# Casting a streamed matrix state to bf16 on GpSimd in place of ScalarE

## The chip, the cores and the metric

The kernel runs on the 8 cores of one Trainium2 chip, the same program on each, with no exchange between them. A core has TensorE (PE; weight loads are shown as PEld), VectorE (DVE), ScalarE (ACT), GpSimd (POOL), SyncE (SP) and 16 DMA engines. The metric is the device time in microseconds of the slowest core, as a median of runs.

## The reference, cut to what matters

One inference step of a decoder layer with three branches: causal pooling, an mLSTM matrix memory and cross-attention to memory tokens. It is computed for 4 prompts of 2048 tokens (D_MODEL 2048) and for 128 samples of 8 new tokens, each of which brings its own state. The part at hand is the matrix memory, of 4 heads and head dimension 512:

```python
s = jnp.einsum('bhtd,bhsd->bhts', q, k) * dw
num = jnp.einsum('bhts,bhsd->bhtd', s, v) + inter_w[..., None] * jnp.einsum('bhvk,bhtk->bhtv', C0, q)
den = jnp.sum(s, axis=-1) + inter_w * jnp.einsum('bhk,bhtk->bht', n0, q)
h = num / jnp.maximum(jnp.abs(den), jnp.exp(-m))[..., None]
C_new = decay[..., None, None] * C0 + jnp.einsum('bhs,bhsv,bhsk->bhvk', w, v, k)
```

For each sample and head a state C0 of 512x512 in f32 is read, used once against q, updated and written back. A core has 16 samples: 64 states of 1 MB in, 64 out.

## The kernel before

A core holds half of a prompt (1024 tokens, with the other half's first 1024 as history) and 16 samples (128 token rows). `schedule()` writes one order of steps, and every engine's program walks through that same list and does its part of each step. So each engine works in that order, and the engines meet at semaphores alone.

The stages are: normalisation and transposes, then the projections for the attention (`cq`, `kt`, `vm`, `cz`), then for each head the projections k, v, q, o and z as groups of 16 accumulating matmuls into one PSUM bank, then the pooling branch (`pv`, `pz`, `grp`), then branch projections with gates (`br`) and the output projection (`out`). `group()` in `schedule()` places work on the samples between these groups from a list of jobs, each with a gap in groups: for head h, `preA`, `preB`, `preC`, and then for each of 16 pieces `("cast", h, r, kc)` with a gap of 1.4 and `("unit", h, r, kc)` with a gap of 2.0. Unit u = 16h + 4r + kc holds 4 samples' slices, 128 partitions by 2048 elements.

What happens to unit u, by engine:

- SyncE (L1603) loads it from `sC` into `C0f[u % 3]`, f32, 1 MB. At the step `unit` of unit u it waits until VectorE has updated the unit, stores it to `Cs` (L1667), waits until the store of unit u-1 has landed, and issues the load of unit u+2 into that buffer.
- ScalarE (L998 to L1005) casts it to `C0b[u % 2]`, bf16, once it has landed (`s_c0l`) and once TensorE has finished with unit u-2 (`s_fnum`). Its done signal is `s_c0b`.
- TensorE at the step `unit` waits for `s_c0b`, does 4 matmuls on `C0b` into bank 7 (L777), and then 4 into other banks for the update (L783).
- VectorE multiplies `C0f` by the decay and adds the 4 banks (L1448), in place.

In a head the stretch with the z groups is recurrent: steps `kT`, `S`, `X`, `ym` for each of 8 chunks. ScalarE there copies kT (L979), scales the state for the next chunk into `Cb` (L990), evicts z (L849) and copies the transposed result (L844); VectorE forms PT, the result and the state `s_gbc` (L1401). In the last head the pooling branch's groups take the place of the next head's k groups, and VectorE adds shifted tiles for it (`pool`, L1207 and L1230), from SBUF to SBUF.

GpSimd computes nothing. It walks through the steps and issues the loads of the memory tokens (`kvl`) and the weight loads into `W`, which has 8 slots of 128x2048 in bf16 (its DMAs cast from f32); k, v, o and z take 4 slots at once. A load is issued at the first step at or after the last use of the slots by their former holder:

```python
while queue and max(wstep[k] for k in wbefore[queue[0]]) <= at:
    k = queue.pop(0)
    behind = max(wbefore[k], key=lambda o: wstep[o])
    pool.wait_ge(*full(wlast[behind]))
    w_load(k)
```

Of the kernel before, what the change touches and what calls it, by code (L numbers as in the profile page):

```python
# [178 lines left out]
def build():  # L179
# [27 lines left out]
    with ExitStack() as es:  # L207
        def sem(n):
            return es.enter_context(nc.semaphore(n))

        def sems(n, k):
            return [es.enter_context(nc.semaphore("%s%d" % (n, i))) for i in range(k)]
# [35 lines left out]
        def at_(n, off, s, d):  # L248
            size = int(np.prod(s[1:])) * (4 if d == F32 else 2)
            assert off % 32 == 0 and off + size <= ARENA, (n, off, size)  # L250
            return nc.alloc_sbuf_tensor_at("s_" + n, list(s), d, offset=base + off)
# [18 lines left out]
        C0f = [at_("C0f%d" % i, (61440, 69632, 113408)[i], [128, 4, 512], F32) for i in range(3)]  # L270
# [3 lines left out]
        C0b = [at_("C0b%d" % i, 83968 + 4096 * i, [128, 4, 512], BF16) for i in range(2)]  # L274
# [49 lines left out]
        s_c0l = sems("c0l", 3); s_c0s = sems("c0s", 3); s_c0b = sem("c0b"); s_fnum = sem("fnum")  # L324
# [9 lines left out]
        def full(key):  # L334
            return s_full[use[key][0]], use[key][1]
# [124 lines left out]
        with nc.Block() as block:  # L460
# [379 lines left out]
            def _(act):  # L840
                def copy_out(key, dst):
                    b = bank(key)
                    act.wait_ge(*full(key))
                    act.copy(out=dst, in_=psb[b][:, 0:dst.shape[-1]]).then_inc(s_drn[b], 1)  # L844
# [13 lines left out]
                for step in steps:  # L858
                    kind = step[0]
# [30 lines left out]
                    elif kind == "cz":  # L890
                        _, fb, tg = step
# [47 lines left out]
                    elif kind == "kp":  # L939
                        _, h, ch = step  # L940
# [3 lines left out]
                    elif kind == "vp":  # L944
                        _, h, ch = step
# [4 lines left out]
                    elif kind == "k":  # L950
                        _, h, i = step
# [3 lines left out]
                    elif kind == "o":  # L955
                        _, h, i = step
# [3 lines left out]
                    elif kind == "z":  # L960
                        _, h, i = step
# [6 lines left out]
                    elif kind == "fa":  # L968
                        _, h, kc = step
                        act.wait_ge(*drained(step))  # L970
                        act.activation(out=Cb[:, kc, :], in_=Cst[:, kc, :], func=AF.Copy, scale=dall[:, 8, h:h + 1]).then_inc(s_cb, 1)
                    elif kind == "fn":
                        h = step[1]
                        act.wait_ge(*drained(step))
                        act.activation(out=nb[:], in_=nst[:], func=AF.Copy, scale=dall[:, 8, h:h + 1]).then_inc(s_nb, 1)
                    elif kind == "kT":
                        _, h, i = step
# [5 lines left out]
                    elif kind == "X":  # L983
                        _, h, i = step
# [6 lines left out]
                    elif kind == "ym":  # L991
                        _, h, i = step
                        u = h * 8 + i
                        if u >= 2:
                            act.wait_ge(s_ym[u % 2], 16 * (u // 2))
                        copy_out(step, yf[u % 2][:])
                    elif kind == "cast":
                        _, h, r, kc = step  # L998
                        u = h * 16 + r * 4 + kc
                        act.wait_ge(s_c0l[u % 3], 16 * (u // 3 + 1))  # L1000
                        if u == 0:
                            act.wait_ge(*full(("sav", 1)))
                        elif u >= 2:
                            act.wait_ge(s_fnum, u - 1)
                        act.copy(out=C0b[u % 2][:], in_=C0f[u % 3][:]).then_inc(s_c0b, 1)  # L1005
                    elif kind == "post":
                        h = step[1]
                        if h:
# [2 lines left out]
                    elif kind == "pv":  # L1011
                        _, fb, tg = step
# [17 lines left out]
                    elif kind == "pz":  # L1030
                        _, fb, tg = step
# [4 lines left out]
                    elif kind == "br":  # L1036
                        _, fb, bi, tg = step
# [8 lines left out]
                    elif kind == "out":  # L1046
                        _, cb, i = step
# [480 lines left out]
            def _(pool):  # L1528
# [37 lines left out]
                for at, step in enumerate(steps):  # L1566
                    kind = step[0]
                    while queue and max(wstep[k] for k in wbefore[queue[0]]) <= at:
                        k = queue.pop(0)
                        behind = max(wbefore[k], key=lambda o: wstep[o])  # L1570
                        pool.wait_ge(*full(wlast[behind]))
                        w_load(k)
                    if kind == "kvl":
                        n = step[1]
                        if n == 0:
                            pool.wait_ge(s_hn, 19)
                            pool.wait_ge(s_sq, 19)
                            pool.wait_ge(s_qx, 5)
                        elif n == 8:
                            pool.wait_ge(*full(("av", 7, 1)))  # L1580
                            pool.wait_ge(s_yc, 16 * 8)
                        if 4 <= n < 8 or n >= 13:
                            pool.wait_ge(*kv_free(n))
                        kv_load(n)
                    elif step == ("o", 3, 0):
                        pool.wait_ge(*full(("fn", 3)))
                        pool.dma_start(out=wpg[:].rearrange("p g d -> p (g d)"), in_=wpg_d).then_inc(s_wpg, 16)
                    elif step == ("preC", 3):
                        pool.wait_ge(*full(("post", 2)))
                        pool.dma_start(out=hist[:].rearrange("p f j r -> p (f j r)"), in_=spT).then_inc(s_hist, 16)  # L1590
                    elif kind == "out" and step[1] == 3 and step[2] < 4:
                        i = step[2]
                        pool.wait_ge(s_yo[i], 16)
                        pool.dma_start(out=xr[i][0][0], in_=xm[(i + 5) * 128:(i + 6) * 128, :]).then_inc(s_xlate[i], 16)
# [240 lines left out]
```

## Time and profile before

| | |
|---|---|
| time, median of 3 runs | 2311.53 us (2309.92 to 2311.67) |
| the profiled execution | 2309.52 us |
| its span, slowest core (core 1) | 2307.8 us |
| spans of the cores | 2291.2 to 2307.8 us |
| mean granted TensorE clock | 0.979 to 0.983 |
| first and last cast of a state, core 1 | 545.6 and 1516.1 us |

The profile is of one execution, on its slowest core. Busy time is the union of an engine's instructions. A wait is an engine's idle time ahead of an instruction and is put down to what ended it. A time line row with "x4" merges four instructions. A clock of 1.0 is 2.4 GHz for TensorE.

### The profile page before, as it was taken

The numbers are of one execution on the slowest core, as the hardware profiler recorded it, in microseconds if no ns is written. First come the engines' busy times: TensorE is split into PE (matmuls) and PEld (weight loads), VectorE is DVE, ScalarE is ACT, GpSimd is POOL, SyncE is SP. The second block draws the span as 40 slices with busy tenths as digits, with TensorE's granted clock in tenths as the row PEclk, the third lists the DMA queues.
The fourth block names the chain that finished last, engine by engine and source line by source line (L and its number), as shares of the span: only waits on it lengthen the run. The fifth ranks groups of instructions, "written<-read, shape, count | busy, mean of one in ns | idle before, by whom it ended". The sixth has DMA issues, their size and how long they took to land.

```text
span 2307.8 us, 37029 instructions; the slowest of 8 cores (2291.2 to 2307.8 us)
## 1 busy us (share of the span) xinstructions
PE 2177.2 (94%) x13338; PEld 1162.5 (50%) x13338; DVE 797.5 (35%) x1575; ACT 613.9 (27%) x1004; POOL 119.7 (5%) x220
## 2 busy tenths in 40 slices
PE   4999999999989899899998988999999999999998
PEld 2666555544444444444444444456666666666543
DVE  3323412044243533425333356652222222222215
ACT  3354320143213432134321352321111111111122
POOL 0000010000000000000000000000000000000000
PEclk9999999999999999999999999999999999999999
DMA  9889758844778467783668768857343343433546
GB/s 255 227 182 184 155 127 146 140 87 145 240 208 218 114 197 225 197 215 84 220 182 225 161 179 222 245 157 182 60 71 68 67 72 61 77 60 65 141 97 237
DMA packets 84687, 357.24 MB, mean 155 GB/s; under 512 B 10258, under 2 KB 18194, under 8 KB 62866
## 3 DMA queue, kind: packets, MB, share of 16 engines
q0 software_dynamic: 39552, 139.64, 35.9%
q1 hardware_dynamic: 40066, 196.89, 24.7%
q10 hardware_dynamic: 4896, 18.35, 2.5%
q8 instruction: 114, 1.87, 0.3%
q14 instruction: 59, 0.48, 0.1%
HBM read 395.45 MB, written 95.29 MB: 213 GB/s over the span
## 4 chain that ended last, share of the span: by engine, by line
PE 80%; DMA 7%; DVE 5%; issue 4%; ACT 3%; DVEq 1%; SPq 0%; ACTq 0%; POOLq 0%
PE ps L484 76%; DMA s_C0f<-sC 4%; PE ps L491 1%; DMA s_W<-w_kv 1%; DMA s_xt<-xm 1%; DVE s_gbc L1401 1%; DVE s_sA L1207 1%; DVE s_C0f L1448 1%; ACT s_C0b L1005 1%; PE ps L783 1%; ACT s_Cb L990 1%; PE ps L650 1%; PE ps L777 1%; DMA Cs<-s_C0f 1%; ACT s_sqj L865 0%
## 5 line engine op out<-in xcount | busy, mean ns | idle before, releaser
L484 PE MATMUL ps<-s_hT,s_W 128*128 128x384 bf16 x4608 | 802.9, 331 | 14.9 <-DVE s_hT L1261 8.1
L484 PEld LDWEIGHTS ps<-s_hT,s_W 128*128 128x128 bf16 x4608 | 452.4, 99 | 324.3 <-issue 41.8
L484 PE MATMUL ps<-s_W,s_hT 128*128 128x512 bf16 x2304 | 525.3, 384 | 9.3 <-DVE s_by L1394 6.4
L484 PEld LDWEIGHTS ps<-s_W,s_hT 128*128 128x128 bf16 x2304 | 222.8, 99 | 280.4 <-issue 33.3
L1448 DVE SCALAR_TENSOR_TENSOR s_C0f<-s_C0f,s_dsall,ps 128x512 f32<-128x512 f32 x256 | 174.2, 743 | 233.3 <-PE ps L783 232.9
L484 PE MATMUL ps<-s_W,s_hp 128*128 128x512 bf16 x1024 | 225.6, 379 | 0.0
L849 ACT ACTIVATE s_bs<-ps 128x384 bf16<-128x384 f32 x144 | 70.6, 490 | 547.5 <-PE ps L484 547.5
L1496 DVE TENSOR_TENSOR s_bt<-ps,s_bs 128x384 f32<-128x384 f32 x96 | 53.6, 558 | 323.2 <-PE ps L484 323.2
L1005 ACT CAST s_C0b<-s_C0f 128x2048 bf16<-128x2048 f32 x64 | 121.1, 1893 | 159.3 <-DMA s_C0f<-sC 149.2
L484 PEld LDWEIGHTS ps<-s_W,s_hp 128*128 128x128 bf16 x1024 | 98.5, 98 | 118.5 <-issue 4.0
L1531 POOL DMA_DIRECT2D s_W<-w_in x112 | 62.8, 564 | 1629.8 <-PE ps L484 1532.5
L484 PE MATMUL ps<-s_yTm,s_W 128*128 128x384 bf16 x768 | 132.6, 326 | 0.0
L484 PE MATMUL ps<-s_W,s_MG 128*128 128x512 bf16 x576 | 124.5, 379 | 1.8 <-DVE s_MG L1503 1.8
L1071 DVE CAST s_R<-ps 128x512 bf16<-128x512 f32 (+2 forms) x80 | 46.8, 585 | 189.4 <-PE ps L484 189.4
L484 PEld LDWEIGHTS ps<-s_yTm,s_W 128*128 128x128 bf16 x768 | 75.1, 98 | 49.7
L484 PEld LDWEIGHTS ps<-s_W,s_MG 128*128 128x128 bf16 x576 | 56.3, 98 | 69.9 <-issue 2.1
L990 ACT ACTIVATE s_Cb<-s_gbc,s_dall 128x512 bf16<-128x512 f32 x112 | 75.6, 721 | 47.7 <-DVE s_gbc L1401 47.1
L1401 DVE SCALAR_TENSOR_TENSOR s_gbc<-s_gbc,s_dall,ps 128x512 f32<-128x512 f32 x128 | 86.9, 742 | 0.0
L1490 DVE TENSOR_TENSOR s_acc<-ps,s_bs 128x384 f32<-128x384 f32 x48 | 26.8, 558 | 148.7 <-PE ps L484 145.9
L484 PE MATMUL ps<-s_yTc,s_W 128*128 128x384 bf16 x384 | 70.2, 326 | 0.0
L484 PE MATMUL ps<-s_yTp,s_W 128*128 128x384 bf16 x384 | 70.2, 326 | 0.0
L849 ACT ACTIVATE s_R<-ps 128x512 bf16<-128x512 f32 x64 | 38.0, 595 | 112.5 <-PE ps L484 111.8
(237 smaller groups left out, 1466.3 us busy)
## 6 DMA issues: line engine op xcount, KB each, us to landing
s_C0f<-sC SPq DMA_DIRECT2D x64, 1024.0 KB, 9.6
Cs<-s_C0f SPq DMA_DIRECT2D x64, 1024.0 KB, 5.6
s_W<-w_in POOLq DMA_DIRECT2D x96, 512.0 KB, 8.1
s_W<-w_in POOLq DMA_DIRECT2D x16, 2048.0 KB, 21.3
s_hp<-hps ACTq DMA_DIRECT2D x32, 512.0 KB, 6.9
s_xt<-xm SPq DMA_DIRECT2D x9, 1024.0 KB, 16.3
s_xt<-xp SPq DMA_DIRECT2D x8, 1024.0 KB, 11.7
s_KV<-ckT POOLq DMA_DIRECT2D x16, 512.0 KB, 15.4
```

Source lines behind the costliest of these rows:

```text
L484: ins = pe.matmul(out, lhsT=lhs[n], rhs=rhs[n], start=(n == 0), stop=(n == len(lhs) - 1))
L491: ins = pe.transpose(out=out[0:a.shape[1], c:c + a.shape[0]], in_=a, identity=ident[0:a.shape[0], 0:a.shape[0]])
L650: ins = pe.matmul(ps[bk][32 * g:32 * g + 32, hh * 256:(hh + 1) * 256], lhsT=qx[:, k, j, :], rhs=KV[kv_place(n0_ + q)[0]][:, c0:c0 + 256], ...
L849: act.activation(out=dst, in_=ps[b][:] if src is None else src, func=func, scale=scale).then_inc(s_drn[b], 1)
L990: act.activation(out=Cb[:, kc, :], in_=Cst[:, kc, :], func=AF.Copy, scale=dall[:, 9 + i, h:h + 1]).then_inc(s_cb, 1)
L1005: act.copy(out=C0b[u % 2][:], in_=C0f[u % 3][:]).then_inc(s_c0b, 1)
L1071: dve.tensor_copy(out=dst, in_=ps[b][:] if src is None else src).then_inc(s_drn[b], 1)
L1401: dve.scalar_tensor_tensor(out=Cst[:, kc, :], in0=Cst[:, kc, :], scalar=dall[:, ch, h:h + 1], in1=ps[b][:], op0=ALU.mult, op1=ALU.add).the ...
L1448: dve.scalar_tensor_tensor(out=C0f[u % 3][:, g, :], in0=C0f[u % 3][:, g, :], scalar=dsall[:, 4 * g + r, h:h + 1], in1=ps[b][:], op0=ALU.mu ...
L1490: dve.tensor_tensor(out=at_acc[:], in0=ps[b][:, 0:TG], in1=bs[tg][:], op=ALU.mult).then_inc(s_drn[b], 1)
L1496: dve.tensor_tensor(out=bt2[q % 2][:], in0=ps[b][:, 0:TG], in1=bs[tg][:], op=ALU.mult).then_inc(s_drn[b], 1)
L1531: pool.dma_start(out=dst, in_=src).then_inc(s_W[wslot[k]], 16)
```

## The change

GpSimd does the 64 casts, at the same place in the order of steps and behind the same waits, and ScalarE does none. In GpSimd's program the weight loads that are due at a step come ahead of that step's cast.

```diff
@@ scalar
-                    elif kind == "cast":
-                        _, h, r, kc = step
-                        u = h * 16 + r * 4 + kc
-                        act.wait_ge(s_c0l[u % 3], 16 * (u // 3 + 1))
-                        if u == 0:
-                            act.wait_ge(*full(("sav", 1)))
-                        elif u >= 2:
-                            act.wait_ge(s_fnum, u - 1)
-                        act.copy(out=C0b[u % 2][:], in_=C0f[u % 3][:]).then_inc(s_c0b, 1)
@@ gpsimd
                         pool.wait_ge(*full(wlast[behind]))
                         w_load(k)
-                    if kind == "kvl":
+                    if kind == "cast":
+                        _, h, r, kc = step
+                        u = h * 16 + r * 4 + kc
+                        pool.wait_ge(s_c0l[u % 3], 16 * (u // 3 + 1))
+                        if u == 0:
+                            pool.wait_ge(*full(("sav", 1)))
+                        elif u >= 2:
+                            pool.wait_ge(s_fnum, u - 1)
+                        pool.tensor_copy(out=C0b[u % 2][:], in_=C0f[u % 3][:]).then_inc(s_c0b, 1)
+                    elif kind == "kvl":
```

## Rows read from the trace of the kernel before

**Rows 1.** The page's head and first section: busy us, share of span, instructions.

```profile
span 2307.8 us, 37029 instructions; the slowest of 8 cores (2291.2 to 2307.8 us)
...
PE 2177.2 (94%) x13338; PEld 1162.5 (50%) x13338; DVE 797.5 (35%) x1575; ACT 613.9 (27%) x1004; POOL 119.7 (5%) x220
```

**Rows 2.** The page's chain that ended last, shares of the span by line.

```profile
PE ps L484 76%; DMA s_C0f<-sC 4%; PE ps L491 1%; DMA s_W<-w_kv 1%; DMA s_xt<-xm 1%; DVE s_gbc L1401 1%; DVE s_sA L1207 1%; DVE s_C0f L1448 1%; ACT s_C0b L1005 1%; PE ps L783 1%; ACT s_Cb L990 1%; PE ps L650 1%; PE ps L777 1%; DMA Cs<-s_C0f 1%; ACT s_sqj L865 0%
```

**Rows 3.** Waits, whole run: engine, line, waited for; us, times, longest us.

```profile
ACT s_C0b L1005 <- DMA s_C0f<-sC: 149.2, 19, 19.7
...
PE ps L777 <- ACT s_C0b L1005: 32.9, 7, 6.6
```

**Rows 4.** Time line around unit 44: start, us, engine, line, instruction, count, idle before.

```profile
1220.30 1.90 ACT L1005 CAST s_C0b<-s_C0f 128x2048 bf16<-128x2048 f32 x1 [14.36 <-DMA s_C0f<-sC]
...
1222.08 0.49 SPq L1603 DMA_DIRECT2D s_C0f<-sC  x1
...
1229.18 0.40 PE L777 MATMUL ps<-s_C0b,s_qm 128*32 128x512 bf16 x4
...
1241.94 1.90 ACT L1005 CAST s_C0b<-s_C0f 128x2048 bf16<-128x2048 f32 x1 [19.74 <-DMA s_C0f<-sC]
...
1244.09 0.62 PE L777 MATMUL ps<-s_C0b,s_qm 128*32 128x512 bf16 x4 [6.28 <-ACT s_C0b L1005]
```

**Rows 5.** The page's costliest groups: busy us, mean ns, idle before.

```profile
L1448 DVE SCALAR_TENSOR_TENSOR s_C0f<-s_C0f,s_dsall,ps 128x512 f32<-128x512 f32 x256 | 174.2, 743 | 233.3 <-PE ps L783 232.9
...
L1005 ACT CAST s_C0b<-s_C0f 128x2048 bf16<-128x2048 f32 x64 | 121.1, 1893 | 159.3 <-DMA s_C0f<-sC 149.2
```

**Rows 6.** Waits of TensorE, whole run.

```profile
PE ps L484 <- DVE s_C0f L1448: 6.9, 8, 4.4
...
PE ps L484 <- ACT s_kT L979: 2.6, 2, 1.6
PE ps L765 <- ACT s_kT L979: 2.2, 1, 2.2
```

**Rows 7.** Chain in order of time, 540 to 1532 us: start, us, what.

```profile
748.10 1.88 ACT s_C0b L1005
...
1352.16 1.66 ACT s_C0b L1005
```

**Rows 8.** Time line of TensorE at units 54 and 55.

```profile
1422.91 0.62 PE L777 MATMUL ps<-s_C0b,s_qm 128*32 128x512 bf16 x4 [4.50 <-ACT s_C0b L1005]
...
1434.85 0.40 PE L777 MATMUL ps<-s_C0b,s_qm 128*32 128x512 bf16 x4 [3.30 <-ACT s_C0b L1005]
```

**Rows 9.** Time line around unit 58.

```profile
1463.68 1.90 ACT L1005 CAST s_C0b<-s_C0f 128x2048 bf16<-128x2048 f32 x1 [1.41 <-DMA s_C0f<-sC]
...
1466.82 0.40 PE L777 MATMUL ps<-s_C0b,s_qm 128*32 128x512 bf16 x4
```

**Rows 10.** Time line of GpSimd.

```profile
696.58 0.75 POOL L1531 DMA_DIRECT2D s_W<-w_in  x1 [40.89 <-PE ps L484]
729.93 0.74 POOL L1531 DMA_DIRECT2D s_W<-w_in  x1 [32.61 <-PE ps L484]
```

**Rows 11.** DMA issues, 540 to 1532 us: KB each, median us to landing.

```profile
s_W<-w_in POOLq DMA_DIRECT2D x10, 2048.0 KB, 23.0
```

**Rows 12.** Busy times of the engines in one stretch, granted clock, DMA share.

```profile
1400.00:1532.00 132.00, 113.86 (x734) 61.38 (x733) 91.86 (x187) 37.39 (x60) 5.81 (x11) 0.94 0.82 224
```

**Rows 13.** Groups of VectorE, 1400 to 1532 us: busy us, mean ns, idle before.

```profile
L1207 DVE TENSOR_TENSOR s_sA<-s_sA 128x368 f32<-128x368 f32 (+7 forms) x36 | 18.7, 518 | 4.1 <-DVE s_sA L1207 0.5
```

**Rows 14.** Time line near 1520 us.

```profile
1517.09 1.60 DVE L1207 TENSOR_TENSOR s_sA<-s_sA 128x300 f32<-128x300 f32 x3
...
1519.17 2.72 DVE L1448 SCALAR_TENSOR_TENSOR s_C0f<-s_C0f,s_dsall,ps 128x512 f32<-128x512 f32 x4
...
1520.06 5.28 PE L484 MATMUL ps<-s_hT,s_W 128*128 128x384 bf16 x16 [4.45 <-DVE s_C0f L1448]
```

## The prediction

> **What bounds the kernel now.** I read the page's first section, then its chain, then the waits, then the time line around one long wait. TensorE is busy for 94% of the span and GpSimd for 5% [rows 1]. So what is worth anything is what makes TensorE wait. The chain names the loads of the sample states, `s_C0f<-sC`, with 4%, and the casts with 1% [rows 2]. The waits say how the two meet: ScalarE idled 149.2 us ahead of 19 casts until a load landed, and TensorE idled 32.9 us in 7 places until a cast was done; a further 6.9 us in 8 places went to VectorE's update of the states [rows 3, 6].
>
> The time line of unit 44 shows the mechanism [rows 4]. SyncE issues its load at 1222.1. The cast starts when it has landed, at 1241.9, nearly 20 us later; ScalarE has by then idled 19.74 us. The cast takes 1.90 us and the matmuls start at 1244.1, after 6.28 us of idle TensorE. The four matmuls then take 0.62 us, where unit 43's took 0.40: TensorE comes out of the wait at the lower of its two clock levels (1.2 and 2.4 GHz) for a while. So in these places the loop is: update of unit u-2, load of u, cast of u, matmuls of u. The cast's duration is a term of that loop. Who runs it matters only through that duration, since the engine is idle ahead of it.
>
> **What the change removes.** 64 casts of 1.89 us, 121.1 us, leave ScalarE [rows 5]. ScalarE's other work does not bound the kernel: of the waits of TensorE that name it, apart from the casts, the largest are on the copy of kT, 2.6 and 2.2 us [rows 6]. The place where a cast holds other work of ScalarE up is the recurrent stretch of each head (kT, S, X, ym with the z groups between), where the chain runs through ScalarE's copies to Cb. It passes a cast there four times, first at 748.1 and last at 1352.2, together 7.3 us [rows 7]. That bounds the gain from above at about 8 us; from below it is nothing, as TensorE has z groups to run meanwhile. I take 3 us, nearer to the 4.8 us of waits for kT's copy, of which a cast explains only a part. Elsewhere (k, v, q, o groups) TensorE hardly waited for ScalarE's evictions, and nothing is gained.
>
> **What it adds: the duration.** No arithmetic instruction of GpSimd is in the trace, so its price D is bounded by rows. Below: ScalarE's 1.89 us for the same 128x2048 elements. Above: VectorE takes 743 ns for an f32 operation on 128x512 [rows 5], four of them 2.97 us. Neither end is hard. I take the middle, 2.4 us: nearest is the cast itself, same shape and types, and I add a quarter because nothing shows GpSimd to be as fast. Of the 7 waits one, at 1434.9 us, stands right behind another, at 1422.9 [rows 8]: its load was issued before that other wait ended, so the delay of the first is swallowed by the second. Six waits remain that each grow by D - 1.9: 6 x 0.5 = 3 us. At D = 2.97 it is 6.5 us. The smallest margin among the units that did not wait is unit 58's, whose cast ends at 1465.6 and whose matmuls start at 1466.8 [rows 9]; so no further place waits up to D = 3.1.
>
> The Trainium skill (GPSIMD Engine Reference, Engine selection) has one-input elementwise work on GpSimd roughly at line rate, and two-input work about twice as slow as on VectorE. By the first, an estimate from the 1.2 GHz it states, the cast would be 1.7 us and the term of the stalls nothing; no row here shows it.
>
> **What it adds: neighbours on GpSimd.** GpSimd's queue also issues the weight loads. A cast may now wait for its state and hold the weight load behind it. But the cast of unit u stands in the order ahead of that unit's matmuls and every weight load waits for TensorE to finish the slot's previous user, so such a load can be late only by what TensorE itself waits at the unit, and by one cast. A block of four slots was loaded at 696.6 and first wanted when the block before it ended, at 729.9; such a load lands in 23.0 us [rows 10, 11]. That is 10 us of cover; past it, each us late is a us of TensorE. I price it at nothing. In the other direction the cast may stand behind a weight load's wait for TensorE; that wait ends with an earlier group, and at a unit like 43 the cast began 8.9 us ahead of the matmuls [rows 4]. Since GpSimd waits for nothing else, most casts start when the load lands, earlier than now. The matmuls keep their place in TensorE's order, so an earlier cast alone gains nothing. SyncE's loads, stores and waits stay as they are: a load is issued when VectorE has updated the unit two before.
>
> **What it adds: VectorE.** In the last head the pooling work runs on VectorE between the units, with 36 additions of 518 ns from one SBUF tile to another; VectorE is busy for 92 of 132 us there [rows 12, 13]. Updates come late: TensorE waited 4.45 us at 1520.1 for one that began at 1519.2, behind such additions [rows 14]. If GpSimd's cast holds VectorE up in this stretch, the delay passes on. The ends are nothing, and three casts at 2.97 us, 9 us (about three of the ten casts there come while additions run that an update waits behind). I take 3 us, the lower third, since the additions leave VectorE free of the rest.
>
> **Sum.** -3 + 3 + 3 = +3 us. The profiled execution took 2309.5 us with a span of 2307.8 [rows 1]; with the change 2312.5. The median of the runs, 2311.5, is 2 us above the profiled one, so I forecast 2314.5 us. A measurement of this kernel can tell about 0.2% (4.6 us) from no change.
>
> **Rivals.**
> 1. *The cast is long.* For it: an engine that has shown no arithmetic here. Against: one input, one output, unit stride. At D = 2.97 the stalls give 6.5 us, VectorE 5, ScalarE -3: +8.5, 2320 us. It decides from D = 2.7 on (stalls 4.8, VectorE 3, less 3). At D = 4 the margin of unit 58 is used up as well: 6 x 2.1 + 0.9 + 6 - 3 = +17, 2328 us. Chance 0.22.
> 2. *VectorE and GpSimd hold each other up*, with D small. Then each of the ten casts of the last stretch delays the additions it meets to its own end; with 2.4 us each and half of them passed on that is 12 us, with the stalls' 3 less ScalarE's 3: 2323 us; with a quarter passed on 2317.5. It decides from 5 us on. For it: VectorE is busy for 70% of that stretch [rows 12]. Against: its updates read one operand from PSUM, as do its evictions. Chance 0.13. The Trainium skill (SBUF — State Buffer, Who interferes with whom) has such a rule: a VectorE instruction with two SBUF inputs and a GpSimd instruction that reads SBUF exclude each other, and the second blocks until the first ends. No row of this trace shows it, as GpSimd computed nothing.
> 3. *ScalarE's relief is worth more*, and the kernel is faster. Place: the recurrent stretches, where a cast stands between the copies to Cb and the z eviction. With the full 8 us, D at 1.9 and no hold-up it gives 2303.5 us; it decides once the gain is 4.6 us above the two costs. For it: the four casts on the chain [rows 7]. Against: TensorE's waits there are short [rows 6]. Chance 0.18.
> 4. *Weight loads come late* behind waiting casts. A load held for 20 us (the longest wait ahead of a cast is 19.7, [rows 3]) with 10 us of cover would stop TensorE for 10 us, once or twice: 2325 to 2335 us. Against: the argument on the order above. Chance 0.05.
>
> **How the numbers follow.** The forecast has 0.42, the rivals 0.22, 0.13, 0.18 and 0.05. Slower by over 0.2% is the sum of rivals 1, 2 and 4, 0.40; faster is rival 3, 0.18; within it 0.42. The likeliest case's own range is 2307 to 2316. The whole range takes in rival 3 to 2304 and rivals 1 and 2 up to D = 4, 2328.
>
> **What the changed profile would show.** The 64 casts on GpSimd and their duration: below 2 us, the term of the stalls is wrong by 3 us; above 2.7, rival 1. TensorE's wait for the cast: 32.9 us, grown by 6 to 7 times D - 1.9. The waits for kT's copy smaller or gone. Additions of the pooling, now 518 ns, longer or with gaps: rival 2. A wait of TensorE for `s_W` after 550 us: rival 4. The prediction fails if the casts start late because of something ahead of them on GpSimd, or if the landing times of the loads move: they are the largest term, and I leave them as they are.

## The result: slower by 0.43%

| | before | changed |
|---|---|---|
| median of the runs | 2311.53 us | 2322.18 us (2319.43 to 2322.47) |
| ratio, 95% interval | | 1.0043 (1.0029 to 1.0058) |
| profiled execution, its span | 2309.52, 2307.8 us | 2321.75, 2319.9 us |
| spans of the cores, mean | 2301.7 us | 2309.6 us |

The kernel became slower by 10.7 us (2322.18 - 2311.53) by the medians and by 0.43%, 9.9 us, by the ratio, more than the 0.2% that can be told from no change. The forecast was 3 us and "within 0.2%". The time is inside the whole range (2304 to 2328) and outside the likeliest case's own (2307 to 2316). In some executions of any kernel the cores of one die show a lower clock and take longer; they are left out of every ratio and range and, from the experiments on, of every median. The profiled core is core 6 now; where I set two traces side by side I use core 1 of both, or the mean over the 8 cores.

The page of the changed kernel, head, first section and two of the costliest groups (busy us, mean ns, idle before):

```profile
span 2319.9 us, 37029 instructions; the slowest of 8 cores (2300.9 to 2319.9 us)
...
PE 2185.0 (94%) x13338; PEld 1166.0 (50%) x13338; DVE 822.1 (35%) x1575; ACT 498.5 (21%) x940; POOL 241.1 (10%) x284
...
L1439 DVE SCALAR_TENSOR_TENSOR s_C0f<-s_C0f,s_dsall,ps 128x512 f32<-128x512 f32 x256 | 174.1, 742 | 228.3 <-PE ps L783 227.9
...
L1572 POOL CAST s_C0b<-s_C0f 128x2048 bf16<-128x2048 f32 x64 | 121.9, 1908 | 532.6 <-DMA s_C0f<-sC 504.5
```

Two things stand here against [rows 1, 5]. The cast costs 1908 ns on GpSimd where it cost 1893 on ScalarE, so its duration is no reason. And VectorE, whose program is unchanged, is busy for 24.6 us more (797.5 to 822.1, the slowest core each time). Its largest group, the update, did not get longer (743 to 742 ns). So other instructions of VectorE did.

Waits of the changed kernel, whole run, core 6, counterparts of [rows 3, 6]:

```profile
POOL s_C0b L1572 <- DMA s_C0f<-sC: 504.5, 44, 40.4
...
PE ps L777 <- POOL s_C0b L1572: 30.7, 8, 6.5
...
PE ps L484 <- DVE s_C0f L1439: 12.2, 7, 8.3
```

TensorE's waits for the cast did not grow; as a mean over the 8 cores, those over 1 us were 27.1 us before and are 23.6 us now. What grew is the wait for VectorE's update of the states: 6.9 to 12.2 us on the two profiled cores, with one of 8.3 us, and 6.4 to 13.9 us as a mean over the 8 cores.

**Where VectorE lost time.** Core 1, time line of the changed kernel at the sample rows' z product in head 1 (start, us, engine, line, instruction, idle before):

```profile
779.91 0.75 POOL L1522 DMA_DIRECT2D s_W<-w_in  x1 [37.32 <-PE ps L484]
780.22 4.45 DVE L1341 TENSOR_TENSOR s_Rs<-s_Rs,s_bz 128x512 bf16<-128x512 bf16 x1 [4.62 <-ACT s_bz L849]
780.65 3.74 POOL L1572 CAST s_C0b<-s_C0f 128x2048 bf16<-128x2048 f32 x2
...
785.15 0.58 PE L484 MATMUL ps<-s_Rs,s_kT_s 128*128 128x128 bf16 x4 [3.00 <-DVE s_rr_ L1373]
```

The product multiplies one SBUF tile by another. It takes 0.43 us in the kernel before; here it takes 4.45 us and ends 0.28 us after the second of two casts. TensorE, which wants its result, idles 3.00 us. The kernel before has that group of matmuls at 782.50 with no idle time ahead of it; it is at 785.15 now, 2.65 us later. In head 2 the same happens with one cast, on the same core:

```profile
1066.34 0.75 POOL L1522 DMA_DIRECT2D s_W<-w_in  x1 [46.67 <-PE ps L484]
...
1066.65 2.63 DVE L1341 TENSOR_TENSOR s_Rs<-s_Rs,s_bz 128x512 bf16<-128x512 bf16 x1 [2.08 <-ACT s_bz L849]
1067.09 1.90 POOL L1572 CAST s_C0b<-s_C0f 128x2048 bf16<-128x2048 f32 x1
...
1071.09 1.89 PE L783 MATMUL ps<-s_Rs,s_kj 32*128 32x512 bf16 x3 [1.97 <-DVE s_by L1385]
1073.07 3.15 PE L484 MATMUL ps<-s_W,s_hT 128*128 128x512 bf16 x7
```

The last row's counterpart in the kernel before, on the same core:

```profile
1069.04 1.24 PE L484 MATMUL ps<-s_W,s_hT 128*128 128x512 bf16 x5 [0.29 <-DVE s_gbc L1401]
```

So the hold costs TensorE twice. From the matmuls on `C0b` to the next z group it takes 4.66 us on this core where it took 3.30 (one wait of 1.97 us in place of four short ones, 1.48 us together), and then the group's first matmuls start every 0.43 us (seven in 3.15 us) in place of every 0.22 (five in 1.24 us), at the lower of the two clock levels (1.2 and 2.4 GHz).

The meeting is not by chance. The weight load waits on GpSimd's queue for TensorE to finish the z group of the sample rows; a cast stands behind it; ScalarE and then VectorE take up the same group. So weight load, product and cast start together on every core: the durations of the product are 2627 to 2631 ns on all 8 cores in head 2 and 4444 to 4447 ns on all 8 in head 1. The weight load's issue is not what holds it: in the kernel before it overlaps the product in the same way (issue at 1063.12 for 0.74 us, product at 1063.43 for 0.43 us). In head 0 no cast follows; in head 3 four weight loads (2.12 us) lie between, and the cast begins at 1350.92 after the product of 1349.15. There the product takes 0.42 us.

In the last head the sufferers are the additions of the pooling. Core 6 of the changed kernel, VectorE's time line:

```profile
1500.21 2.36 DVE L1198 TENSOR_TENSOR s_sA<-s_vb 128x382 f32<-128x382 bf16 x1 [2.84 <-ACT s_pvf L1020]
...
1505.85 0.56 DVE L1198 TENSOR_TENSOR s_sA<-s_vb 128x382 f32<-128x382 bf16 x1
...
1508.48 2.28 DVE L1203 SCALAR_TENSOR_TENSOR s_pT<-s_sA,s_vb 128x368 bf16<-128x368 f32 x1
...
1525.60 2.23 DVE L1203 SCALAR_TENSOR_TENSOR s_pT<-s_sA,s_vb 128x368 bf16<-128x368 f32 x1
...
1530.60 2.71 DVE L1439 SCALAR_TENSOR_TENSOR s_C0f<-s_C0f,s_dsall,ps 128x512 f32<-128x512 f32 x4
```

GpSimd's and TensorE's time lines of the same core there:

```profile
1525.55 1.89 POOL L1572 CAST s_C0b<-s_C0f 128x2048 bf16<-128x2048 f32 x1 [6.59 <-DMA s_C0f<-sC]
```

```profile
1531.49 5.07 PE L484 MATMUL ps<-s_hT,s_W 128*128 128x384 bf16 x16 [8.35 <-DVE s_C0f L1439]
```

The same instruction (`s_sA<-s_vb`, 128x382) takes 0.56 us with no cast beside it and 2.36 us beside one. The wait that was 4.45 us in [rows 14] is 8.35 us. The counterpart of [rows 12], busy times of 1400 to 1532 us, has VectorE at 98.76 us where it was 91.86:

```profile
1400.00:1532.00 132.00, 108.71 (x714) 59.26 (x712) 98.76 (x176) 18.40 (x51) 27.07 (x22) 0.91 0.81 212
```

And that of [rows 13], the additions in the same stretch, 566 ns on average where they were 518:

```profile
L1198 DVE TENSOR_TENSOR s_sA<-s_sA 128x368 f32<-128x368 f32 (+7 forms) x36 | 20.4, 566 | 4.1 <-DVE s_sA L1198 0.5
```

**All overlaps, counted.** Of the 8 cores' traces of the changed kernel, mean ns of one instruction of VectorE by what GpSimd does meanwhile (computed from their single instructions):

```
instruction (inputs)                       no cast beside   beside a cast
s_C0f update (1 SBUF, 1 PSUM)              742 (1628)       742 (420)
s_gbc update (1 SBUF, 1 PSUM)              740 (936)        740 (88)
s_pT, 128x368 (2 SBUF), begun in a cast    542              2104 (12)
s_sA<-s_sA, 128x368 (2 SBUF), begun in one 542              2108 (2)
s_sA<-s_vb, 128x382 (2 SBUF)               557              2136 (8)
sample rows' z product (2 SBUF)            425 (16)         3537 (16; one or two casts)
s_kp, tensor_scalar, bf16 (1 SBUF)         344              1290 (18)
s_ux copy, 128x240, bf16 (1 SBUF)          231 (56)         1932 (8)
```

The numbers in brackets are instances.

An instruction with two SBUF inputs that begins more than 0.03 us inside a cast ends 0.02 to 0.54 us after that cast's end, whatever its own length. Those of the pooling that began 0.1 to 0.5 us ahead of the cast ran unheld, but the z product, recorded 0.42 to 0.44 us ahead, was held. Of the updates, which have one operand in PSUM, none was held (at most 750 ns). By the rule that the prediction's second rival cites from the Trainium skill (SBUF — State Buffer, Who interferes with whom), a VectorE instruction with two SBUF inputs and a GpSimd instruction that reads SBUF exclude each other; the trace agrees, 542 against 2104 ns.

**By stages.** Mean over 8 cores of the time between the first matmul (L777) of one unit and of another, us; "17" is the stretch from unit 15 to 17, and so on. The stretches to 17 and 35 hold most of the recurrent parts of heads 1 and 2; that of head 3 is spread over those to 49 and 53 (on core 1 it has its kT copies from 1300 to 1379 us, and unit 49 is at 1340, unit 53 at 1410). "waits" are TensorE's waits over 1 us at L777.

```
                 to 0   15    17    31    35    47   49   53   57   60   63   to end  span   waits
before           552.3 199.6 73.0 188.4 105.3 155.6 60.9 69.9 44.2 31.9 37.6 782.9 2301.7 27.1
changed          552.2 198.6 75.2 187.3 109.4 155.5 61.9 66.4 42.8 35.7 41.5 783.1 2309.6 23.6
changed, again   553.5 199.7 75.3 188.8 108.3 155.8 61.3 66.8 43.7 35.7 41.8 783.1 2313.9 27.7
```

Lost: 2.2 + 4.1 + 1.0 in the stretches to 17, 35 and 49 and 3.8 + 3.9 from unit 57 to 63, 15.0 us. Gained: 1.0 + 1.1 + 0.1 in the projection stretches and 3.5 + 1.4 between units 49 and 57, 7.1 us. Net 7.9 us as a mean of the cores. The repeat, on another chip, shows the losses again (13.7 us in the same five stretches) and the gain in units 49 to 57 (3.6 us), but not the 1 us gains of the projection stretches.

A stretch can lose time by idle TensorE or by a lower clock. Means of the 8 cores:

```
                              to 17          35            49            53            57 to 63
idle TensorE, us, before      6.5            8.8           4.5           5.9           9.3
                  changed     8.4            9.2           3.9           4.5           16.0
granted clock, before         0.971          0.974         0.983         0.918         0.936
                  changed     0.960          0.936         0.952         0.959         0.892
```

From unit 57 to 63 most of the loss is idle time, 6.7 of 7.7 us. In the stretch to 35 only 0.4 of 4.1 us is; the rest goes with the granted clock, which falls from 0.974 to 0.936 (0.947 and 3.0 us in the repeat). The 1.0 us in the stretch to 49 (0.4 us in the repeat) has no held product behind it, as shown above, and less idle time than before.

### The profile page after: what moved, and what is told of

It reads as the page before. It is cut to its first block, busy times and chain, and to the rows that moved or that the text cites. A ratio compares the mean times of both kernels' runs of the same rounds, so it can differ in the third digit from the quotient of the medians.

```text
span 2319.9 us, 37029 instructions; the slowest of 8 cores (2300.9 to 2319.9 us)
## 1 busy us (share of the span) xinstructions
PE 2185.0 (94%) x13338; PEld 1166.0 (50%) x13338; DVE 822.1 (35%) x1575; ACT 498.5 (21%) x940; POOL 241.1 (10%) x284
## 4 chain that ended last, share of the span: by engine, by line
PE 81%; DMA 7%; DVE 6%; issue 4%; ACT 1%; DVEq 1%; POOL 0%; SPq 0%; ACTq 0%; POOLq 0%
PE ps L484 77%; DMA s_C0f<-sC 4%; DMA s_W<-w_kv 2%; DVE s_sA L1198 1%; PE ps L491 1%; DMA s_xt<-xm 1%; DVE s_C0f L1439 1%; PE ps L783 1%; DVE s_gbc L1392 1%; PE ps L650 1%; PE ps L777 1%; DVE s_pT L1203 1%; POOL s_C0b L1572 0%; PE ps L738 0%; ACT s_sqj L865 0%
## 5 line engine op out<-in xcount | busy, mean ns | idle before, releaser
L1572 POOL CAST s_C0b<-s_C0f 128x2048 bf16<-128x2048 f32 x64 | 121.9, 1908 | 532.6 <-DMA s_C0f<-sC 504.5
L484 PEld LDWEIGHTS ps<-s_W,s_MG 128*128 128x128 bf16 x576 | 56.3, 98 | 69.9 <-issue 2.1
```

Of the source, the lines that this page charges most:

```text
L484: ins = pe.matmul(out, lhsT=lhs[n], rhs=rhs[n], start=(n == 0), stop=(n == len(lhs) - 1))
L1572: pool.tensor_copy(out=C0b[u % 2][:], in_=C0f[u % 3][:]).then_inc(s_c0b, 1)
```

## The experiments

My theory after the result: the cast itself costs no more, and the whole loss is VectorE held during casts, in two places, less a gain from ScalarE's relief. The main rival: the loss comes from when the casts start (behind weight loads, or later after a landing), whoever is held. Each kernel was timed against the kernel before on the same chip, whose medians were 2313.51 us for the first four runs, 2323.66 us for the next four and 2315.86 us for the last four; a ratio is against that one. The stage times called "before" are always those of the table above; on these chips the kernel before was timed, but its trace was not kept.

**Heads 0 to 2 alone.** GpSimd casts in three heads, ScalarE in the last one.

```diff
@@ scalar
+                    elif kind == "cast" and not (step[1] < 3):
+                        ...
+                        act.copy(out=C0b[u % 2][:], in_=C0f[u % 3][:]).then_inc(s_c0b, 1)
@@ gpsimd
-                    if kind == "cast":
+                    if kind == "cast" and (step[1] < 3):
```

> GpSimd casts the units of heads 0 to 2 (48 casts), ScalarE those of head 3 (16 casts). Theory (lock): GpSimd's cast takes 1.9 us like ScalarE's, and the loss of 10.7 us comes from VectorE instructions that read two SBUF tiles or run in a fast mode and are held until a cast ends: in the recurrent stretches (mean over the cores +2.2 us from unit 15 to 17, +4.1 us from unit 31 to 35, +1.0 from 47 to 49) and in the pooling stretch of head 3 (+7.7 us from unit 57 to 63), less a gain of 4.9 us from unit 49 to 57. So here +6 to +7 us: 2317 to 2319 us, unit 57 to 63 as before, 69.5 us. Rival (landing times moved, or casts late behind weight loads): the last stretch does not depend on who casts there, and 57 to 63 stays near 77 us.

Measured: 1.0022 (1.0013 to 1.0031). Units 57 to 63 take 71.1 us (69.5 before, 77.2 changed), the stretches to 17 and 35 take 75.5 and 108.3 us, as in the changed kernel. The pooling's additions are back, the z product is not (core 2, by line: min/median/max ns):

```profile
L1209 DVE TENSOR_TENSOR s_sA<-s_vb x24: 455/540/558, 1375.4 to 1522.3; 128x368 f32<-128x368 bf16 x4, 128x370 f32<-128x370 bf16 x4, 128x374 f32<-128x374 bf16 x4, 128x382 f32<-128x382 bf16 x4
```

```profile
L1352 DVE TENSOR_TENSOR s_Rs<-s_Rs,s_bz x4: 425/1527/4444, 500.4 to 1354.2; 128x512 bf16<-128x512 bf16 x4
```

The two losses are separate, and each goes with the casts of its own head. The time, 0.22% or 5.1 us, is a little under the 6 to 7 us expected.

**The last head alone.** The complement: `step[1] == 3` on GpSimd, the rest on ScalarE.

> GpSimd casts only the units of head 3 (16 casts), ScalarE the other 48. Theory (lock): up to unit 47 as before; then -4.9 us from unit 49 to 57 and +7.7 us from 57 to 63: +3 us in the mean over the cores, 2314 to 2317 us. The z product of the sample rows of heads 0 to 2 takes 425 ns again. Rival (casts late behind weight loads, or landing times moved everywhere): about a quarter to half of the 10.7 us, spread over the units.

Measured: 1.0012 (1.0002 to 1.0022). The stretch to 17 is back at 72.6 us, and the product takes 425 ns in every head. The stretch to 35 is at 107.1 us, only halfway back, although it was expected as before; its idle time is back (8.8 us), its granted clock is not (0.956, 0.974 before). So 1.8 us of this stretch can move with the clock alone, for a reason not found. Over all traces it takes 104.9 to 107.1 us where its product is not held by whole casts and 107.7 to 109.4 us where it is. Units 57 to 63 take 77.8 us. The two halves cost 0.22% and 0.12%; together 0.34%, beside 0.43% and 0.34% for the whole change in its two measurements. As a mean of the cores each half costs 5.6 us, together more than the 7.6 us of the whole change in its repeat, so the halves do not simply add. The last head's own price is small because its stretch holds the relief's gain too (to 53: 66.3 us, 69.9 before).

**Casts in fourths.** GpSimd does four casts of 128x512 for each unit.

```diff
-                        pool.tensor_copy(out=C0b[u % 2][:], in_=C0f[u % 3][:]).then_inc(s_c0b, 1)
+                        for g in range(4):
+                            pool.tensor_copy(out=C0b[u % 2][:, g, :], in_=C0f[u % 3][:, g, :]).then_inc(s_c0b, 1)
```

TensorE and VectorE wait for `s_c0b` at `4 * u + 4`.

> All casts on GpSimd, each as four instructions of 128x512. Theory (lock): a held VectorE instruction waits for one fourth, about 0.5 us, and not for up to 1.9 us, unless GpSimd's next fourth wins each time. The z product of the sample rows falls from 1981 ns to below 1000 ns, the loss to a quarter or a third: 2312 to 2315 us. The casts as a whole get a little longer, 2.0 to 2.4 us, which adds up to 6 x 0.3 us. Rival (the loss has nothing to do with the length of one instruction): 2322 us or, with the longer casts, more.

Measured: 1.0017 (1.0008 to 1.0026). Half right: 3.9 us are lost, where a quarter or a third of the loss was expected. The stretches to 17 and 35 are restored (72.0 and 105.5 us) and the z product is held for one fourth only (core 4):

```profile
L1341 DVE TENSOR_TENSOR s_Rs<-s_Rs,s_bz x4: 426/570/725, 502.6 to 1350.2; 128x512 bf16<-128x512 bf16 x4
```

The last stretch is not: units 57 to 63 take 76.6 us. The time lines of VectorE and of GpSimd on core 4 show why:

```profile
1502.24 4.25 DVE L1198 TENSOR_TENSOR s_sA<-s_sA 128x380 f32<-128x380 f32 x3
```

```profile
1503.82 2.27 POOL L1573 CAST s_C0b<-s_C0f 128x512 bf16<-128x512 f32 x4
...
1521.90 3.06 POOL L1573 CAST s_C0b<-s_C0f 128x512 bf16<-128x512 f32 x4 [4.95 <-DMA s_C0f<-sC]
```

Of the three additions in the first row two took 0.55 us; the third, begun at 1503.55, took 2.94 us and ended 0.40 us after the fourth of the fourths. GpSimd's next fourth began each time while the addition was held. At 1521.90 the two engines alternated instead, and both were slower: the fourths took 0.61, 0.92, 0.85 and 0.84 us. Over the 8 cores 16 additions of the pooling were held through all four fourths (2707 ns on average) and so were 8 bf16 copies, while about 120 instructions of VectorE were held across two fourths (673 ns on average). Splitting bounds a hold only where the engines happen to alternate.

**Cast ahead of the weight load.** Where both are due, GpSimd's cast comes first in its queue, so it no longer waits for the z group.

```diff
                     while queue and max(wstep[k] for k in wbefore[queue[0]]) <= at:
+                        if casts and casts[0][0] >= at and ...:
+                            cast(casts.pop(0)[1])
                         k = queue.pop(0)
```

> All casts on GpSimd, but a cast that would stand behind a weight load's wait goes ahead of that load. Theory (lock): in the recurrent stretches the cast and the z product of the sample rows are both released by the same z group, through the weight load's wait; apart from each other the product takes 425 ns again and the 2.2 + 4.1 + 1.0 us of those stretches are gone, but not the 7.7 us of the last stretch: 2314 to 2317 us. Rival (weight loads late behind casts cost the time): this makes weight loads later still, and the time goes above 2322 us.

Measured: 1.0009 (0.9997 to 1.0021), which can't be told from no change. The stretch to 35 is back at 105.6 us, that to 17 is at 73.7 and the z product at 973 ns on average (425 before, 1981 changed): free in head 2, and still held by one cast, 2.6 us, in head 1. The stretch to 49 is not back (62.1 us), and units 57 to 63 stay long, 76.8 us. TensorE did not come to wait for weights that were now issued later. So in the recurrent stretches the order in GpSimd's queue made the meeting; this is the part of the rival that holds (when a cast starts decides whom it meets), and its price still runs through VectorE.

**Loads issued earlier, with the cast on ScalarE.** SyncE issues the load of unit u+2 before it waits for the update and the store of unit u.

```diff
+                        if 3 <= u + 2 < 64:
+                            sp.wait_ge(s_c0s[(u + 2) % 3], 16 * ((u + 2) // 3))
+                            c0_load(u + 2)
                         for g in range(4):
                             sp.wait_ge(*drained(("C0", u, g)))
                         sp.dma_start(out=Cs[u], in_=C0f[u % 3][:].rearrange("p g v -> p (g v)")).then_inc(s_c0s[u % 3], 16)
-                        if 3 <= u + 2 < 64:
-                            ...
```

> ScalarE casts, as before the change; SyncE issues the load of unit u+2 as soon as the store of unit u-1 has landed, ahead of waiting for VectorE's update of unit u. This tests the loop that the prediction read from the trace: update, load, cast, matmuls. At unit 44 the load could go 7 us earlier (the store of unit 41 landed at 1214.9, the load went at 1222.1). If the loop's loads are the largest loss, most of TensorE's 27 us (mean over the cores) of waits for casts go, and some 10 us of the lower clock level behind them: 2275 to 2290 us. Rival (the loads are bound by the bandwidth and land when they land): the waits stay, 2308 us and above.

Measured: 2301.31 us, 0.9895 (0.9877 to 0.9913): faster by 22 us by the medians (2323.66 - 2301.31) and by 24 us by the ratio. The 2275 to 2290 us expected were 24 to 39 us below 2313.7, so this is their small end. TensorE's waits for the cast fell from 27.1 to 12.2 us as a mean of the cores; the stretches to 15, 31 and 47 gained 5.4, 9.5 and 6.3 us. TensorE's waits for the cast, core 2:

```profile
PE ps L777 <- ACT s_C0b L1005: 10.7, 5, 2.8
```

**The same with the cast on GpSimd.**

> The same early loads with all casts on GpSimd. Theory (lock): the loss is VectorE's and not in the waits for casts, so it stays when these waits are gone: 6 to 12 us above the run with early loads and ScalarE's casts. Rival (the loss is the cast's place in the loop of loads): the two are equal within 3 us.

Measured: 2309.05 us, 0.9933 (0.9918 to 0.9948), 7.7 us above the one before by the medians and 8.8 us by the ratios. With less than half of the waits for casts left (10.2 us), the change still costs 8 to 9 us on the slowest core. As a mean of the 8 cores, over four runs each, it costs only 3.6 us (2290.6 to 2294.2), 7.2 on the cores of one die and 0.1 on those of the other, and in the two traces nothing. There the stretches to 17 and 35 lose as in the original (2.8 and 2.3 us), units 57 to 63 lose 1.9 us in place of 7.7, and other stretches gain as much. So the loss of the recurrent stretches does not come from the loop load, cast, matmul that the prediction started from, but what the last stretch loses changes with the loads, and so with when its casts start, which is the rival's point; that was not tried by itself.

**Every cast twice.** GpSimd does each cast, then does it again; TensorE and VectorE wait for the second.

> GpSimd does every cast twice in a row and signals after the second. It doubles both suspected costs, the cast's duration in the loop and the time in which VectorE can be held. The duration term by the prediction: 6 places x 2.0 us = 12 us more in TensorE's waits for casts (mean 24 to 36 us). The lock: the held VectorE instructions grow again, the loss of 8 us (mean of the cores) to 12 to 20 us. Together 2336 to 2346 us. Rival (no lock, only the duration): 2334 us, with the z product of the sample rows unchanged against the changed kernel.

Measured: 2356.96 us, 1.0135 (1.0117 to 1.0154), 31 us (ratio) to 33 us (medians) more than the kernel before. The 2336 to 2346 us expected were 22 to 32 us above 2313.7. The parts came out otherwise. The waits for the cast grew to 31.6 us as a mean, 8.0 us over the changed kernel's first trace and 3.9 over its repeat, where 12 was expected. The pooling's additions grew again (`s_pT` 807 ns on average where the changed kernel has 635, `s_sA<-s_vb` 809 and 680, `s_sA<-s_sA` 659 and 542), and units 57 to 63 took 87.8 us, 10.6 over the changed kernel. The z product did not: 1524 ns on average, at most 2631, where the changed kernel has 1981 and 4447; in both heads it is held by the first cast only. A wait stands between the two casts of a pair here and leaves 0.14 us (1080.80 to 1080.94, core 1), while the two casts of 3.74 us above followed each other at once. TensorE's waits, core 0:

```profile
PE ps L777 <- POOL s_C0b L1576: 34.8, 6, 8.0
...
PE ps L484 <- DVE s_C0f L1439: 21.5, 7, 8.8
```

Another 1.9 us of cast costs 21 to 25 us more (31 to 33 less the change's 10.0 or 7.9, 0.43% or 0.34% of 2324 us). 10.6 us of it lie in units 57 to 63, where VectorE is held, and 10.2 us in the projection stretches (to 15, 31 and 47: 4.3 + 4.1 + 1.8), where TensorE's idle time grew by 5.5 us. Part of that is the chip: the stretches ahead of unit 0 and behind unit 63, where no state is cast, are 3 us longer each than in the changed kernel's trace. Against the mixed kernel below, on the same chip, the three projection stretches are 7.3 us longer. So a duration term exists, as the prediction had it; in the change it was nothing because the cast did not get longer.

**Fourths on GpSimd, the last 8 units on ScalarE.**

```diff
@@ scalar
+                    elif kind == "cast" and step[1] * 16 + step[2] * 4 + step[3] >= 56:
+                        ...
+                        act.copy(out=C0b[u % 2][:], in_=C0f[u % 3][:]).then_inc(s_c0b, 4)
```

> GpSimd casts units 0 to 55 in fourths, ScalarE the last 8 units, those of the pooling stretch. Theory (lock): the fourths leave the recurrent stretches as before the change (72.0 and 105.5 us against 73.0 and 105.3), the relief of ScalarE in head 3 stays (-4.9 us from unit 49 to 57), and the last stretch is as before, 69.5 to 71 us. So 3 to 5 us faster than before the change: 2308 to 2311 us where that stands at 2313.5. Rival (any compute on GpSimd costs): above 2314 us.

Measured: 2321.09 us, 0.9981 (0.9968 to 0.9993): 0.19% faster than the kernel before, on the edge of what can be told. That is 4.4 us, as expected (the absolute time was expected for another chip). Both losses are gone (to 17: 72.4 us, to 35: 104.9, 57 to 63: 71.1) and the gain in units 49 to 53 stays (65.5 us, 69.9 before). So the relief of ScalarE is real and worth about 4 us in that stretch, once nobody pays for it.

**The same with the early loads.** The edits of the last and of the early loads together.

> Early loads, GpSimd casts units 0 to 55 in fourths, ScalarE the last 8. Theory (lock): the gain of the early loads (1% against before) and that of the mixed kernel (0.2%) lie in different places and add up: ratio 0.985 to 0.989, 0 to 4 us faster than early loads with ScalarE's casts. Rival (with early loads ScalarE is no longer in the way): equal to it within 2 us.

Measured: 2284.67 us, 0.987 (0.9856 to 0.9885), the fastest of all. It beats both kernels.

**The relief where it pays.** As the last kernel, but GpSimd casts only units 48 to 55.

> Early loads, and GpSimd casts only units 48 to 55, in fourths, which is the recurrent stretch of head 3; ScalarE the other 56. The relief of ScalarE was seen only there (66.4 against 69.9 us from unit 49 to 53). Theory: 2 to 4 us faster than early loads with ScalarE's casts, with no loss elsewhere. Rival (the relief is worth as much in every recurrent stretch): slower than the mixed kernel with early loads by 2 us or more.

Measured: 2285.72 us, 0.988 (0.9861 to 0.99), not to be told from the last one. Against ScalarE's casts with early loads, the next kernel, the stretch from unit 49 to 53 takes 65.9 us in place of 70.1, and no other differs by more than 0.7 us.

**Early loads on ScalarE, and the change, once more,** on the chip of the last two.

> Early loads with ScalarE's casts once more, on the chip of the two mixed kernels, as their base: ratio 0.988 to 0.992 against before.

> The changed kernel as it is, once more, on the chip of the others: ratio 1.003 to 1.006 against before if the first result holds; under 1.002 if it was the chip's.

Measured: 2292.41 us, 0.9905 (0.9889 to 0.992), and 2322.96 us, 1.0034 (1.0022 to 1.0045). The change repeats, and GpSimd's share in the best kernel is 7.7 us (2292.41 - 2284.67) by the medians, 0.35% by the ratios. In the repeat the slowest core and the mean of the cores lose the same, 7.5 and 7.6 us, as means over the runs.

## What the prediction had right and what it had wrong

**The bound and the loop: right.** TensorE's waits decide, and the loads lead the largest of them. Early loads took 14.9 us of the 27.1 us of waits away and 22 to 24 us of time.

**The duration, +3 us: mis-sized.** I had D = 2.4 us between 1.89 and 2.97 and it is 1.908; the term is 0. Two casts in a row took 3.74 us together, which bears the recorded duration out. The quarter added to ScalarE's 1.89 us had no row behind it. The estimate that the prediction made from the Trainium skill (GPSIMD Engine Reference, Engine selection), 1.7 us, was nearer than mine and its term was nothing, as measured. The mean wait for the cast even fell by 3.5 us in the first trace and stayed (27.7 us) in the repeat.

**ScalarE's relief, -3 us: right in size and in kind, in one head of three.** I placed it in the recurrent stretches, with 4.8 us of waits for kT's copy as its measure. It shows in units 49 to 57, 4.9 us (3.5 + 1.4) and 3.6 us in the repeat, and the 3.5 us up to unit 53 are the recurrent part of head 3. In the kernel before TensorE waits there 1.03 us at 1356 and 1.59 us at 1380 for kT's copy (core 1), each behind a cast that ScalarE began at 1352.2 and 1375.6; those are the 2.6 us of [rows 6]. In the changed kernel, on the same core, they are

```profile
PE ps L484 <- ACT s_kT L979: 0.3, 1, 0.3
```

and 2.6 to 0.3 us as a mean of the cores; the other 2.2 us stay. With that the granted clock from unit 49 to 53 rises from 0.918 to 0.959. In heads 1 and 2 it gains at most 0.6 us, in the kernel that holds nothing there for long (fourths, below 0.73 us; 72.4 and 104.9 us against 73.0 and 105.3). When nobody pays for it the relief brings 0.19%, so rival 3 could not come out ahead.

**Weight loads, nothing: right.** From 550 us to the end of this part TensorE waits on no core for a weight load by more than 0.5 us, and issuing the casts ahead of the loads harmed nothing.

**Neighbours on GpSimd: wrong.** The prediction says that the cast may stand behind a weight load's wait and that this is free. For TensorE's matmuls it is. But that wait ends with a z group, and VectorE starts its product of the same group then; the cast, released at the same moment, held it on every core. Cost in the stretches to 17 and 35: 6.3 us, 5.3 in the repeat.

**VectorE, +3 us: the step that failed.** It looked at the last head alone and took a third of its upper bound. There the loss is 7.7 us (3.8 + 3.9), close to that bound of 9; another 7.3 us came in the stretches to 17, 35 and 49, where the prediction priced nothing. 15.0 us stand where it had 3. I took a partial hold ("leave VectorE free of the rest"); the changed kernel shows none: an instruction with two SBUF inputs waits for the end of the cast, 1.5 us more for one of 0.54 us, and the addition that is held stands in front of an update for which TensorE waits.

The sum with measured terms is 0 - 7.1 + 15.0 = +7.9 us as a mean of the cores; 2.2 of the 7.1 us lie in projection stretches and did not repeat. On the slowest core it was 12.1 us in the profiled executions, 10.7 by the medians, and 7.1 in the repeat (2322.96 - 2315.86). There the slowest core loses no more than the mean, so the larger number belongs to the one pair of executions.

That the time fell inside the whole range is luck. The sum's own case missed it, and the range reaches up to 2328 us for a cast of 4 us or a full hold; it was the hold.

So rival 2, which had 0.13, is what happened, and the result lies in its 2317.5 to 2323 us. It came in part by another path than it says: besides the casts of the last stretch there were the recurrent stretches. The argument against it, that updates and evictions read PSUM, is right about those (742 ns in the 420 that met a cast and in the others), but it was no reason: the instructions that read SBUF twice are few and stand in the chain. Of the signs that the prediction named, the additions got longer (518 to 566 ns), the waits for the cast stayed, and the waits for kT's copy fell from 4.8 to 2.5 us.

**Open.** Why a z product recorded ahead of the cast is held and an addition recorded ahead of it is not. Why the two engines take turns over the fourths at one place and not at another, and whether the gap of 0.14 us is what let the z product in when every cast was done twice. With early loads the change costs 7.2 us on one die and 0.1 on the other; no run explains that. With early loads alone the stretch to 49 was longer (66.1 and 64.6 us against 60.9) while the projection stretches gained: TensorE waits there 2.8 us for VectorE's PT where it waited 0.5, as a mean of the cores, and what delays PT was not tried. That from unit 57 to 60 was longer too (35.3 and 36.2 us against 31.9).

## What to carry to other kernels

Before work with an SBUF source goes to GpSimd, list VectorE's instructions with two SBUF inputs (and its bf16 copies and tensor_scalar, which were held here too) and ask which of them TensorE waits for. Each can cost the whole of GpSimd's instruction, and an idle GpSimd says nothing about it. The hold shows as a longer duration of the held instruction and not as a wait: look for a maximum far above the median of one shape. Two queues released by the same event run together every time, so look at what else an event releases before calling a wait in a queue free. Move the work where such instructions are few and the hold can be kept short, as units 0 to 55 in fourths, and leave the rest: that turned +0.43% into -0.19%. And what is idle ahead of a load is worth more than who casts: the early loads gave 1.05%.

## What the hardware showed that was not expected

- GpSimd cast 128x2048 from f32 to bf16 in 1.91 us, ScalarE in 1.89 us; a fourth of it was recorded with 0.61 to 0.62 us undisturbed, and four in a row took 2.27 us together, a fifth more than the whole.
- The z product was recorded 0.42 to 0.44 us ahead of the cast, as long as it needs in all, and was still held to 0.29 us after the cast's end, while pooling additions recorded 0.1 to 0.5 us ahead of a cast ran at their own 542 ns. The recorded start doesn't tell who goes first.
- `s_kp`, a bf16 tensor_scalar with one SBUF input, was held as well: 344 to 1290 ns on average, at most 2333. So was a bf16 copy from SBUF to SBUF, 231 to 1932 ns.
- Four short casts in a row held one addition through all four (2.94 us for 0.55) at one place and alternated with VectorE's at another, where they took 0.84 to 0.92 us in place of 0.61.
